# Hybrid recurrence and attention block on eight cores: the meta tokens' projections as one 64-column block, key units in one bank, sixteen weight slots in the feed-forward part

### What does this kernel compute?

```python
h = LayerNorm_emb(concat(meta_tokens, x))            # (B, 16+1024, 1024)
p = h @ W_in         # columns: q/f/i/g (512 each), attention q 512, k 128, v 128, two gates 1024 each
f = lb + (1.0 - lb) * sigmoid(f_pre); k = 1.0 - f; v = i_in; log_f = log(f)
# hgrn2_chunk, chunks of 64 (the 16 meta tokens are the first chunk, from a zero state)
b = cumsum(log_f)
o = (masked q k^T decays) @ v + (q * exp(b)) @ state
state = exp(b_last) * state + (k * exp(b_last - b))^T @ v
# branch B: each chunk of 64 sees the meta tokens, the chunk before and itself
m = sigmoid(gate_A) * (A @ W_pa) + sigmoid(gate_B) * (B @ W_pb)
h = LayerNorm(alpha*h + m @ W_o)
h = LayerNorm(alpha*h + relu(h @ W_up)^2 @ W_down)   # W_up 1024x4096, W_down 4096x1024
return h[:, 16:]
```

### What does the change do?

Meta tokens: tile 1's first 32 columns are stored side by side as high and low parts, in one stationary block of 64 columns (`stack`). `ext_f` and `ext_i` then take two products for each 128 inputs (block by high weights, block by low weights) instead of three with 16 rows; the low-by-low part comes with it. For `ext_f` ScalarE copies the 64-row result to `parts` and one more product with a 0/1 matrix `sel` (made by GpSimd) adds both halves; for `ext_i` the 64 rows go on as they are, and `sg`, `fl`, `kk`, `eD`, `vv` of the meta tokens have 64 rows, with rows that are no meta token masked by `valid`.

Key units: `own_kv` and `ext_kv` write to two halves of one PSUM bank, and the units behind them shift by one bank. Their order against `decay_sums(0)`, `i0` and `keys_values(0)` changes.

Feed-forward: four more weight slots over buffers that are free by then (hT, xb, pin and others), used from `up1` on, so that 16 granules are in turn. The output leaves in three pieces (512, 256, 256 columns) instead of two of 512. For the two residual norms VectorE adds the epsilon and GpSimd does the power alone.

Orders: ScalarE and VectorE do high and low parts, `hT_high(2)`, `values(0)`, `decays(0)`, `ext_kv`'s copies, `forget(1)` and `kk` at other places. The diff is cut; left out are declarations, and renamings such as `ps[:, u % 2]` to `ps[:, bank(name)]` and `w_hi[:, slot_of(g), :]` to `high_of(g)`.

```diff
 RING, SLOTS = 4, 12
+MORE = 4
...
+
+N_MORE = UNITS[U["up1"]][1][0]
...
         return (g - N_RES) % RING
-    return [4, 5, 6, 7, 8, 9, 10, 11, 2, 3, 0, 1][(g - N_A) % SLOTS]
+    turn = g - N_A
+    if g >= N_MORE:
+        period, at = divmod(g - N_MORE, SLOTS + MORE)
+        if at < MORE:
+            return SLOTS + at
+        turn = N_MORE - N_A + SLOTS * period + at - MORE
+    return [4, 5, 6, 7, 8, 9, 10, 11, 2, 3, 0, 1][turn % SLOTS]
...
+
+    more_raw = [sb(f"more_raw{n}", [P, GRAN], at=at) for n, at in enumerate(
+        (at_hi, at_x + 4 * D, at_prior + 24 * HALF, at_prior))]
+    more_lo = [sb(f"more_lo{n}", [P, GRAN], F32R, at=at) for n, at in enumerate(
+        (at_hi, at_x + 4 * D, at_prior + 24 * HALF, at_prior))]
+    more_hi = [sb(f"more_hi{n}", [P, GRAN], F32R, at=at) for n, at in enumerate(
+        (at_hi + 4 * D, at_pin, at_prior + 8 * HALF, at_prior + 16 * HALF))]
...
                 granule_done(sp, before)
-            sp.dma_start(w_raw[:, slot_of(g), :], weights[g]).then_inc(w_landed[slot_of(g)], 16)
+            elif slot_of(g) == SLOTS:
+                unit_done(sp, f"i{PRIOR - 1}")
+            elif slot_of(g) == SLOTS + 1:
+                unit_done(sp, "pb1")
+            elif slot_of(g) == SLOTS + 2:
+                sp.wait_ge(dve_m, 2)
+            elif slot_of(g) == SLOTS + 3:
+                sp.wait_ge(pe_mT, 2)
+            sp.dma_start(raw_of(g), weights[g]).then_inc(w_landed[slot_of(g)], 16)
...
         norm_rows(ln2_g[0], ln2_b[0], ln2_in)
-        for c in range(2):
+        for c, cs in enumerate(OUT_PIECES):
             sp.wait_ge(dve_out, c + 1)
-            sp.dma_start(out[:, HALF * c:HALF * (c + 1)], y[:, HALF * c:HALF * (c + 1)]).then_inc(out_saved, 16)
-        sp.wait_ge(out_saved, 32)
+            sp.dma_start(out[:, cs], y[:, cs]).then_inc(out_saved, 16)
+        sp.wait_ge(out_saved, 16 * len(OUT_PIECES))
...
             bank_free(u)
-            product(name, ps[0:rows, u % 2, 0:n],
+            product(name, ps[0:rows, bank(name), columns(name)],
                     lambda k: (hT_hi[:, s, k, 0:rows], hT_lo[:, s, k, 0:rows]), 0,
...
+
+        def meta_tokens(name):
+
+
+            pe.wait_ge(act_stack, 1)
+            pe.wait_ge(dve_stack, 1)
+            u = U[name]
+            bank_free(u)
+            ids = UNITS[u][1]
+            for at, g in enumerate(ids):
+                pe.wait_ge(*lo_sem(g))
+                s = slot_of(g)
+                for k in range(2):
+                    cs = slice(HALF * k, HALF * (k + 1))
+                    mm(ps[0:PAIR, bank(name), :], stack[:, 2 * at + k, :], w_hi[:, s, cs], at == k == 0, False)
+                    ins = mm(ps[0:PAIR, bank(name), :], stack[:, 2 * at + k, :], w_lo[:, s, cs], False,
+                             at == len(ids) - 1 and k == 1)
+            ins.then_inc(pe_unit, 1)
+
+        def meta_sum():
+
+            act_took(pe, "ext_f")
+            pe.wait_ge(pool_sel, 1)
+            mm(ps[0:PAIR, 4, :], sel[0:PAIR, :], parts[0:PAIR, :], True, True).then_inc(pe_sum, 1)
...
                 pe.wait_ge(const_in, 64)
-                mm(ps[0:META, 4, :], tri[0:META, 0:META], sg[0:META, :], True, True).then_inc(pe_D, 1)
+                for half in range(2):
+                    rows = slice(32 * half, 32 * (half + 1))
+                    last = mm(ps[rows, 4, :], tri[rows, rows], parts[rows, :], True, True)
+                last.then_inc(pe_D, 1)
                 return
...
         tokens("q", 0, after={1: lambda: transpose_tokens(1)})
-        tokens("ext_f", 1, META)
+        meta_tokens("ext_f")
         transpose_tokens(2)
...
         transpose4(7, lambda h: qpre[:, P * h:P * (h + 1)], pe_qT)
-        tokens("ext_i", 1, META)
+        meta_sum()
+        meta_tokens("ext_i")
         tokens("f0", 2)
+        tokens("own_kv", 0, n=256)
         decay_sums(0)
-        tokens("own_kv", 0, n=256)
         tokens("ext_kv", 1, n=256)
+        tokens("i0", 2)
         keys_values(0)
-        tokens("i0", 2)
         transpose_tokens(3)
...
             act.wait_ge(pe_hT, i + 1)
+            if i == 1:
+                copy(stack[:, :, 0:32], ps[:, 2:4, :].rearrange("p b (k n) -> p (b k) n", n=P)[:, :, 0:32]
+                     ).then_inc(act_stack, 1)
             copy(hT_hi[:, tile_slot(i), :, :].rearrange("p k n -> p (k n)"),
...
             unit_done(act, name)
-            copy(dst, ps[0:rows, U[name] % 2, 0:n]).then_inc(act_unit, 1)
+            copy(dst, ps[0:rows, bank(name), 0:n]).then_inc(act_unit, 1)
         def forget(c):
-            rows, name = (META, "ext_f") if c == 0 else (P, f"f{c - 1}")
+            if c == 0:
+                act.wait_ge(pe_sum, 1)
+                fn(sg[0:PAIR, :], ps[0:PAIR, 4, :], ACT.Sigmoid).then_inc(act_meta, 1)
+                return
+            rows, name = P, f"f{c - 1}"
             unit_done(act, name)
...
                 act.wait_ge(dve_loglo, c - 1)
-            fn(sg[0:rows, :], ps[0:rows, U[name] % 2, :], ACT.Sigmoid).then_inc(act_unit, 1)
+            fn(sg[0:rows, :], ps[0:rows, bank(name), :], ACT.Sigmoid).then_inc(act_unit, 1)
         def values(c):
-            rows, name = (META, "ext_i") if c == 0 else (P, f"i{c - 1}")
+            rows, name = (PAIR, "ext_i") if c == 0 else (P, f"i{c - 1}")
             if c >= 2:
...
         def logs(c):
-            rows = META if c == 0 else P
             if c:
...
             if c == 0:
-                fn(sg[0:META, :], fl[0:META, :], ACT.Ln).then_inc(act_ln, 1)
-                fn(kk[0:META, :], fl[0:META, :], ACT.Copy, scale=-1.0, bias=1.0).then_inc(act_k, 1)
+                rows = slice(0, PAIR)
+                fn(parts[rows, :], fl[rows, :], ACT.Ln, scale=valid[rows, 10:11], bias=valid[rows, 11:12]).then_inc(act_ln, 1)
+                fn(kk[rows, :], fl[rows, :], ACT.Identity, scale=valid[rows, 12:13], bias=valid[rows, 10:11]
+                   ).then_inc(act_k, 1)
                 return
...
             copy(log_hi[:, :], sg[:, :]).then_inc(act_loghi, 1)
+            if c > 1:
+                keys(c)
+
+        def keys(c):
             act.wait_ge(dve_kd, c)
...
         def decays(c):
-            rows = META if c == 0 else P
+            rows = PAIR if c == 0 else P
             act.wait_ge(pe_D, c + 1)
...
         own_high(0)
-        w_high(2)
+        w_high(3)
         own_high(1)
...
         taken("q", qpre[:, :])
+        taken("ext_f", parts[0:PAIR, :], PAIR)
+        hT_high(2)
         w_high(14)
...
         forget(0)
-        hT_high(2)
         act.wait_ge(pe_qT, 1)
...
         log_tables()
+        values(0)
         w_high(16)
...
         fn(decay[:, :], heads4(pin[:, 2, :])[:, :, CHUNK - 1], ACT.Exp).then_inc(act_Eq, 1)
-        values(0)
-        decays(0)
         forget(1)
         def keys_and_values(t, name):
-            unit_done(act, name)
-            kv = ps[:, U[name] % 2, :]
+            unit_done(act, "ext_kv")
+            kv = ps[:, bank(name), columns(name)]
             copy(ktm[:, t, :, 0, :], kv[:, 0:P].rearrange("p (j d) -> p j d", j=2))
...
+        logs(1)
+        decays(0)
         keys_and_values(0, "own_kv")
-        logs(1)
+        keys_and_values(1, "ext_kv")
         w_high(17)
         for n in range(NL + 1):
-            if n == 3:
-                keys_and_values(1, "ext_kv")
-            elif n == 5:
+            if n == 5:
                 w_high(18)
...
             fn(X[:, n, :], X[:, n, :], ACT.Exp).then_inc(act_E, 1)
+        keys(1)
         act.wait_ge(pe_KV, 1)
...
         copy(oaT[:, :, :].rearrange("p h n -> p (h n)"), ps[:, 7, :]).then_inc(act_oaT, 1)
-        w_high(52)
+        w_high(50)
         for kg in range(2):
...
             s = tile_slot(i)
+            if i == 1:
+                dve.wait_ge(act_stack, 1)
+                dve.wait_ge(act_hi, 2)
+                V.tensor_tensor(stack[:, :, 32:64], ps[:, 2:4, :].rearrange("p b (k n) -> p (b k) n", n=P)[:, :, 0:32],
+                                stack[:, :, 0:32].bitcast(F32), ALU.subtract).then_inc(dve_stack, 1)
             dve.wait_ge(act_hi, i + 1)
...
-            rows = META if c == 0 else P
-            act_took(dve, "ext_f" if c == 0 else f"f{c - 1}")
+            rows = PAIR if c == 0 else P
             if c == 0:
+                dve.wait_ge(act_meta, 1)
                 dve.wait_ge(act_lb, 1)
+            else:
+                act_took(dve, f"f{c - 1}")
             link(V.tensor_tensor(sg[0:rows, :], sg[0:rows, :], omlrow[0:rows, :], ALU.mult))
...
         own_norm(1)
-        w_low(2)
+        w_low(3)
         own_low(1)
...
         V.tensor_tensor(sg[:, :], lbrow[:, :], omlrow[:, :], ALU.subtract).then_inc(dve_lbd, 1)
-        w_low(13)
         hT_low(2)
...
         stats_x(3)
+        w_low(15)
+        forget(1)
+        norm_x(3)
         w_low(16)
         decayed_keys(0)
-        forget(1)
-        norm_x(3)
         log_low(1)
...
             dve.wait_ge(dve_stats, n + 1)
```

(79 more changed lines are left out.)

7 lines of the change are left out of this document (4 added, 3 removed).

### What did one profiled run look like?

How to read it: one execution, slowest core, us unless ns; L and a number is a source line. 1 busy time by engine, 2 the same in 40 slices (tenths; PEclk the granted TensorE clock), 3 DMA queues, 4 the chain that set the end, 5 groups by cost and what they waited for, 6 DMA issues and landing times.

```text
span 344.0 us, 4373 instructions; the slowest of 8 cores (341.1 to 344.0 us)
## 1 busy us (share of the span) xinstructions
PE 322.2 (94%) x1653; PEld 260.1 (76%) x1653; DVE 256.3 (75%) x340; ACT 213.0 (62%) x285; POOL 29.1 (8%) x44
## 2 busy tenths in 40 slices
PE   5588999999999999999999998989999999999991
PEld 5466557888778788788788873777888888888881
DVE  2689859898985758585526787989976966966865
ACT  1385587877544397646628967627775875865710
POOL 0002007900010001000000020010000000000001
PEclk9899999999999999999999999999888888888886
DMA  7998760655516000034999999895999999999701
GB/s 170 334 333 277 203 184 3 178 166 177 152 36 227 20 3 0 0 124 137 284 356 325 298 299 318 292 309 170 302 313 341 317 346 311 316 337 306 252 0 61
DMA packets 22996, 73.75 MB, mean 214 GB/s; under 512 B 4032, under 2 KB 4288, under 8 KB 22848
## 3 DMA queue, kind: packets, MB, share of 16 engines
q1 hardware_dynamic: 22976, 73.48, 67.5%
HBM read 72.39 MB, written 1.05 MB: 213 GB/s over the span
## 4 chain that ended last, share of the span: by engine, by line
PE 73%; DVE 14%; DMA 6%; ACT 3%; issue 2%; POOL 1%; POOLq 0%; SPq 0%; DVEq 0%; ACTq 0%
PE ps L458 69%; DVE w_lo L1122 5%; DMA w_raw<-in_weights 4%; DMA rows<-in_t_rows 2%; PE ps L550 2%; PE ps L544 2%; ACT w_hi L845 1%; DVE X L1276 1%; DVE stats L1128 1%; DVE X L1275 1%; DVE xb L1136 1%; ACT hT_hi L845 0%; PE ps L536 0%; POOL rstd L1561 0%; DVE rtmp L1288 0%
## 5 line engine op out<-in xcount | busy, mean ns | idle before, releaser
L1122 DVE TENSOR_TENSOR w_lo<-w_raw,w_hi 128x1024 fp32r<-128x1024 f32 x114 | 132.9, 1221 | 8.3 <-ACT w_hi L845 8.3
L845 ACT ACTIVATE w_hi<-w_raw 128x1024 fp32r<-128x1024 f32 x114 | 112.7, 1050 | 13.5 <-DMA w_raw<-in_weights 13.5
L458 PE MATMUL ps<-w_hi,hT_hi 128*128 128x512 f32 (+2 forms) x280 | 113.1, 404 | 6.7 <-DVE w_lo L1122 5.9
L458 PE MATMUL ps<-w_hi,hT_lo 128*128 128x512 f32 (+2 forms) x280 | 110.3, 394 | 0.0
L458 PE MATMUL ps<-w_lo,hT_hi 128*128 128x512 f32 (+2 forms) x280 | 110.2, 394 | 0.0
L458 PEld LDWEIGHTS ps<-w_hi,hT_hi 128*128 128x128 f32 (+1 forms) x280 | 53.0, 189 | 22.0 <-issue 7.5
L458 PEld LDWEIGHTS ps<-w_hi,hT_lo 128*128 128x128 f32 (+1 forms) x280 | 52.9, 189 | 12.6
L458 PEld LDWEIGHTS ps<-w_lo,hT_hi 128*128 128x128 f32 (+1 forms) x280 | 53.0, 189 | 11.1
L458 PE MATMUL ps<-w_hi,uT_hi 128*128 128x512 f32 (+1 forms) x68 | 29.1, 428 | 0.0
L458 PE MATMUL ps<-w_lo,uT_hi 128*128 128x512 f32 (+1 forms) x68 | 28.4, 418 | 0.0
L458 PE MATMUL ps<-w_hi,uT_lo 128*128 128x512 f32 (+1 forms) x68 | 28.4, 418 | 0.0
(11 more groups left out here) (212 smaller groups left out, 385.3 us busy)
## 6 DMA issues: line engine op xcount, KB each, us to landing
w_raw<-in_weights SPq DMA_DIRECT2D x118, 512.0 KB, 6.5
xb<-in_x_prior SPq DMA_DIRECT2D x7, 512.0 KB, 6.7
gates<-in_b_gate SPq DMA_DIRECT2D x1, 1024.0 KB, 5.8
rows<-in_ln_g SPq DMA_DIRECT2D x2, 512.0 KB, 8.3
rows<-in_ln_b SPq DMA_DIRECT2D x2, 512.0 KB, 9.5
rows<-in_t_rows SPq DMA_DIRECT2D x1, 576.0 KB, 7.3
xb<-in_x_own SPq DMA_DIRECT2D x2, 256.0 KB, 4.5
rows<-in_t_rows SPq DMA_DIRECT2D x1, 512.0 KB, 9.6
```

The costliest lines, as they stand in the source:

```text
L458: return nc.tensor.matmul(o, lhsT, rhs, start=start, stop=stop, skip_group_check=True)
L845: return fn(dst, src, ACT.Copy)
L1122: V.tensor_tensor(w_lo[:, s, :], w_raw[:, s, :], w_hi[:, s, :].bitcast(F32), ALU.subtract).then_inc(dve_wlo, 1)
```

### How fast was the old version?

| | before |
|---|---|
| median of 3 runs | 346.24 us (345.52 to 347.17) |
| the profiled execution's own time | 346.13 us |
| its span on the slowest core (core 4) | 344.0 us (all cores 341.1 to 344.0) |
| granted TensorE clock, mean of core 4 | 0.935 of full |
| granted clock from 25 to 240 us | 1.00 |
| granted clock from 240 to 320 us | 0.81 to 0.83 |
| TensorE busy, VectorE busy, ScalarE busy | 322.2, 256.3, 213.0 us |
| DMA engines' busy share, 170 to 205 us and 240 to 320 us | about 1.0 |
| TensorE's waits for a low part (`w_lo`) | 5.9 us in 5 waits, longest 3.0 |

### Faster or slower?

The edit cost 0.59% of the run time.

The changed kernel took 348.35 us (median; 347.26 us the fastest), the kernel before 345.96 us on the same chip: ratio 1.0059, 95% interval 1.0041 to 1.0078. It is slower by 0.6% (2.0 us by the ratio, 2.4 us by the medians), where 3.7 us faster were forecast; the time lies outside the range.

What follows compares the result with a forecast made beforehand. The prediction took TensorE to bound the kernel at both ends of the change, as far as VectorE lets it. 2.8 us early plus 0.9 us at norms and output, 0 from slots, gave 3.7 us: 342.5 us, between 340.2 and 345.2.

Steps and rivals of the forecast that it cites:

- The count of products: Meta-token units: 16 TensorE products of 0.23 to 0.24 us leave, 3.7 us; with the summing product added, net 3.5 us.
- The product that adds the two halves: Joined meta-token block on TensorE: the one product that sums the parts puts 0.25 us back.
- how much of TensorE's gain reaches the end: From the granule landing at 65 us through VectorE to Amat at 94 us: 2.8 of 3.5 us counted.
- No gain from four more weight slots: Feed-forward stretch: 48 products take 12.61 us at clock 0.81, TensorE waits for nothing; slots load earlier, 0 us counted.
- The norms and the last stores: Both residual norms (about 0.5 us at the end, 0.3 at the first) and smaller last output piece: 0.9 us counted.
- The way named for a slower end: Feed-forward part: granted clock falls from 0.81 to 0.77, products grow by 5 us, kernel takes 347.5 us; slower: chance 0.04.

### Why was the prediction wrong?

The main cause of the slowdown is the new order of work on ScalarE and VectorE just behind q's product, in front of the own tile's decays. ScalarE was made to wait for the meta tokens' unit and for a transposed tile ahead of two weight high parts, a table load and the own forget gate's sigmoid, which it used to do in that time. The copy of the transposed tile's high part, moved forward alone in the kernel before, made it slower by 0.72% (0.46 to 0.99; medians of 342.3 us against 339.5). With ScalarE's and VectorE's orders at that place put back in the changed kernel, the last merge of the two branches (up to which all of the loss arises) came 1.2 of the lost 2.4 us earlier in the median over the cores, and 2.0 us earlier on the two cores where ScalarE waited for no weights there. That is read from traces; the kernel's time fell by 1.9 us, with an interval too wide to tell the two apart.

The order explains the loss, and not why the forecast gain is missing. With it put back the best cores only come back to the kernel before (178.4 us from q's copy to the last merge, where 178.05 was the median before), though TensorE reaches the next tile's unit 2.5 us earlier there (9.68 us behind q's copy, before 12.22). With all of ScalarE's and VectorE's orders put back up to the QE product (VectorE's product of q with its decays) the kernel took 347.2 us against 345.8: 1.6 of the 2.4 us came back and no gain came. In none of these runs did the time won on TensorE reach the last merge. For what is left of the loss no run isolates the cause; two steps of the new order stood in these runs too, ScalarE's copy of the meta tokens' sums ahead of the sigmoid and TensorE's later decay sums of the meta tokens.

**The count of products was right, their net was not quite.** The prediction took sixteen products off TensorE and one back, 3.5 us net. Sixteen products of 0.23 us left, as predicted. The product that adds the two halves was put at 0.25 us and is two instructions, 1.0 us in all. TensorE reached the next tile's unit 2.6 us earlier.

**The step that failed: how much of TensorE's gain reaches the end.** The prediction read the chain of waits, saw the load released by TensorE and then VectorE, and counted 2.8 of 3.5 us. But a second path led to the same place at almost the same time: the own sigmoid on ScalarE, the scan on VectorE, GpSimd's decays, the products on `X`. In the kernel before, ScalarE passes that sigmoid without waiting for the meta tokens' products; the diff put the wait for them ahead of it. The sigmoid came 3.9 us later, the scan 2.1 us, the QE product 2.4 us. TensorE arrived early and waited: 2.2 us for one low part, behind which some of its products ran 0.43 us apart, the clock's lower level, instead of 0.23. Where the prediction had 2.8 us faster, the stretch up to the last merge measured 2.4 us slower (180.42 us from q's copy instead of 178.05).

**A collision that was not counted.** The late decays of GpSimd met VectorE's eight short products in a row. One decay took 4.88 us where the longest had taken 1.6 to 2.0. When VectorE was made to hold back it took 2.2 us; when VectorE had more work directly behind, 6.0 us. So the length follows from what VectorE does beside it: in all three runs the decay ended 0.48 us behind the last of VectorE's unbroken row of operations with two SBUF inputs. By the Trainium skill, "SBUF — State Buffer", section "SBUF: two separate sides", VectorE operations with two SBUF inputs and GpSimd operations that read SBUF share one pair of ports; whichever starts first has it for its whole instruction, and the other "fully blocks". The trace agrees that they conflict, and not with that order: the decay had started at 66.97 us and was still held through a row of VectorE operations that started behind it (68.6 to 71.4 us). The long decay costs less than it looks: with it gone (2.0 to 2.2 us) neither VectorE's holding back nor the older orders brought a gain of their own.

**No gain from four more weight slots: right here, and only at this clock.** At a granted clock of 0.81 a feed-forward block of 48 products takes 12.61 us, before and after. Where 1.00 is granted a block takes 10.9 us, with twelve slots the loads become the limit, and with twelve slots instead of sixteen the changed kernel took 341.4 us against 337.1. There the slots outweigh the loss: the changed kernel is faster than the one before, 0.9938 (0.9901 to 0.9975). The prediction judged this step from rows at 0.81 and did not say that they hold for no other clock.

**The norms and the last stores: 0.9 us forecast, about 0.3 found.** One GpSimd step of each residual norm went to VectorE, and the output leaves in three pieces. The first norm gave 0.3 us (from the last sum to the scale 2.27 us, before 2.61). At the last one the scale starts 2.73 us behind the last sum instead of 3.14, since GpSimd's second step is gone:

```profile
339.23 1.40 DVE L1593 SCALAR_TENSOR_TENSOR y<-y,mv,rows 128x512 f32<-128x512 f32 x2
339.39 0.99 POOL L1716 TENSOR_TENSOR rstd<-rstd,neghalf 128x1 f32<-128x1 f32 x1 [108.38 <-DVE rstd L1586]
340.67 1.54 DVE L1596 SCALAR_TENSOR_TENSOR y<-y,rstd,rows 128x512 f32<-128x512 f32 x3
341.45 1.33 SPq L507 DMA_DIRECT2D out<-y  x3
```

(start and duration in us, engine, line, operation.) VectorE's subtraction of the mean now ends the wait, not GpSimd. From the start of the scale to the end of the span it takes 4.6 us, before 4.1: the end with the third piece and its store took the 0.4 us back.

**The way named for a slower end** was a granted clock of 0.77 in the feed-forward part. It did not happen: 0.81 to 0.82 before and after. That the kernel could end slower was given a chance of 0.04, though the diff reordered two engines that are nearly dense in that stretch; that was too little.

### What carries over to other kernels?

The chain of waits names one path; when a diff moves instructions on an engine that works in order, walk also the paths that end just beside it, and ask for each moved instruction what it waits for and what now stands behind that wait. Time won on TensorE is worth nothing until the latest of the other paths is earlier too. An old order on one engine need not fit a new order on another: put back alone it made ScalarE wait 4.4 us for a TensorE step that had moved. Judge buffer depth at the clock at which the kernel may run: the same four slots were worth nothing at a granted clock of 0.81 and 1.3% at 1.00 (341.4 against 337.1 us).

### What did the runs show of the hardware?

- One GpSimd operation of 128x256 elements took 0.6 us when undisturbed and 4.88 us beside an unbroken row of VectorE operations that ended in eight products of 0.41 us. It took 6.02 us when one more low part followed directly, and 2.20 us when VectorE held back the eight products. In all three it ended 0.48 us behind VectorE's row. The eight products kept their 0.41 us; a little later, beside GpSimd's last steps, single VectorE operations were longer too (two products 0.73 and 1.26 us, a low part 1.58 instead of 1.22).
- Two chips gave the same kernel two feed-forward clocks: 0.81 (12.6 us for 48 products) and 1.00 (10.9 us), a difference of some 6 us for the kernel before (345.96 against about 340 us), and the change was 0.6% slower on the one and 0.6% faster on the other.
- The chip alone does not set that clock. In 9 of the 17 executions of the changed kernel on the first chip one or two pairs of its cores had a mean clock of 0.975 and more and spans of 331 to 335 us, where the others had 343 to 347 (one execution of 361.75 us left aside). With all of ScalarE's and VectorE's early orders put back the trace shows 1.00 from 240 to 320 us on cores 4 and 5 and 0.81 to 0.82 on the other six.
